# Issuing the first two gathers of expert rows one block earlier, in a hybrid decoder step with a hierarchical MoE

## The chip, the cores and the metric

One Trainium2 chip, one of its cores. The metric is the device time of one execution in microseconds (us); the time before is the median of three runs.

## What is computed

One decoder layer on 1024 prompt tokens and 8 x 4 sample tokens, 1056 rows of 1024 channels in float32. Three token mixers (gated DeltaNet, a spatial-gating MLP, RWKV-7) run on the normalised input and are projected back to the residual. Then comes the part that the change touches, a mixture of experts with routing for each token:

```python
def hier_moe(h, p):
    gl = h @ p['router_group_w'] + p['router_group_b']
    gsel = jnp.argmax(gl, axis=-1)
    gw = jnp.take_along_axis(jax.nn.softmax(gl, axis=-1), gsel[..., None], axis=-1)
    ...
    top_v, top_i = lax.top_k(el_sel, TOP_K_IN_GROUP)
    tw = jax.nn.softmax(top_v, axis=-1) * gw
    ...
    for e in range(N_EXPERTS):
        he = jax.nn.silu(h @ p['expert_w_gate'][e]) * (h @ p['expert_w_up'][e])
        y = y + gate[..., e:e + 1] * (he @ p['expert_w_down'][e])
```

with 16 experts of 512 hidden channels. A final RMSNorm ends the layer.

## The kernel before

The kernel is written by hand for each engine: every engine has its own list of instructions in a block, and the order between engines is made with semaphores. A block ends in a barrier of all engines. Three blocks follow one another: the mixers (up to L1340), `output_stage` (L2088: output projection, router, and the table that assigns rows to slots; in short the routing block), and `experts` (L3022).

The routing block writes the normalised rows to the DRAM tensor `h2_rows` and the residual to `sum_rows` (SyncE's queue, `out_rows`, L2210), and at its end the tables: TensorE builds a table of slots (L2603), VectorE copies it (L2975), TensorE spreads it (L2606), and VectorE turns it into `route.idx` (L2977, the row numbers of the first four slots), `route.token` (L2978, those of all slots) and `route.weight` (L2980). GpSimd's last instruction there is a product for the table (L2303). SyncE issues the weights of the first expert (L2240, L2242, 2 MB each for gate, up and down) and then waits until all rows of `h2_rows` and `sum_rows` have landed (L2243 to L2245).

In `experts` a slot is 32 rows of one expert. For each slot GpSimd gathers the rows with an indirect DMA into one of four ring buffers (`gather`, L3105; 128 partitions of 256 floats, 128 KB), copies them to `xg` (L3119) in `next_rows` (L3109), VectorE transposes them (`rows_T`, L3252) and scales them into `xT` (`channels`, L3259), TensorE multiplies by gate and up (`gate_up`, L3165), ScalarE applies silu (L3218), VectorE multiplies and transposes (`hidden`, L3263), TensorE multiplies by down (`down_before`, L3178), ScalarE weights the result (`rows_out`, L3220) and GpSimd adds it to `sum_rows` with an indirect DMA (`add_rows`, L3121). TensorE's order is gate_up of slot q, then down of slot q-1. Ahead of the first `gate_up` it runs sixteen products of the identity (L3168), which nothing reads. On SyncE the weights of the second expert wait for the first gather (L3085), those of the third for the first copy to `xg` (L3087). VectorE issues `channels` of slot 1 once `gate_up` of slot 0 has ended (L3283), and enters a loop with slot 2 (L3287), whose bound it loads from `route.first`.

GpSimd's order at the head of `experts` is: gathers of slots 0 and 1; for slot 0 the index copy and the copy to `xg`; gathers of slots 2 and 3; for slot 1 the index copy, the gather of slot 4 and the copy to `xg`; then slot 2 in the same way.

Of the kernel before, what the change touches and what calls it, by code (L numbers as in the profile page):

```python
# [17 lines left out]
ALU = mybir.AluOpType  # L18
# [3 lines left out]
P = 128  # L22
D = 1024
# [7 lines left out]
TILES = NT + 1  # L31
# [31 lines left out]
FIN_SEMS = "w x0 x1 x2 x3 x4 x5 x6 x7 x8 ones rstd y out".split()  # L63
# [2 lines left out]
GATE_DVE = {"inputs": 1, "ready": 2, "sums": 3, "decays": 4}  # L66
NEAR_OUT = {"rows_A": 16, "inverse_A": 32, "rows_C": 48, "inverse_C": 64}
ROWS_SLOT, SLOTS, RING = 32, 96, 4
RESIDUAL_AT, ROUTE_SIZE = 2496, 448
SPARE = ROWS_SLOT * RING  # L70
ROUNDS = (SLOTS + 1) // RING + 1
# [101 lines left out]
def build(nc, A, O, debug=None):  # L173
    with ExitStack() as root:
        root.enter_context(nc.allow_non_contiguous_dma(reason="small transposed parameters and state rows"))

        def sems(prefix, names):
            return Names(**{n: root.enter_context(nc.semaphore(prefix + n)) for n in names})

        s = Names(**{n: nc.alloc_semaphore(name="s_" + n) for n in SEMS})  # L180
        ps = root.enter_context(nc.psum_tensor("ps", [P, 8, 512], F32))
        C = Ctx(nc, root)
        m = Names()
# [27 lines left out]
        pre = [Q.sb(f"pre_{u}", P, 3 + SEQ + NB * (3 + TB)) for u in range(2)]  # L211
# [40 lines left out]
        gc_sample = nc.dram_tensor("sample_log_decay_rows", [H, NS], F32, kind="Internal").ap()  # L252
# [70 lines left out]
        def pbank(b):  # L323
# [3 lines left out]
        g = Names(qkv=qkv, zg=zg, ub=ub, cb=cb, lw=lw, bb=bb, kk=kk, vec=vec, g_all=g_all, beta_all=beta_all,  # L327
                            gcum=gcum, kdf=kdf, gl_all=gl_all, glS=glS)
        x_first = place("residual_first", RESIDUAL_AT + NT * D, P, D)
        early = sems("pre_", "zz z s w x0 out final".split())  # L330
# [3 lines left out]
        with nc.Block() as block:  # L334
# [656 lines left out]
            def _(dve):  # L991
# [347 lines left out]
                for j in range(1, 31):  # L1339
# [8 lines left out]
                      idx=F.sb("gather_rows", P, RING, dt=U32), exps=F.sb("choice_exps", P, TILES, NG + 1), valid=F.sb("valid_sample_row", P, 1),  # L1348
# [2 lines left out]
        h2_rows = nc.dram_tensor("h2_rows", [NTOK + SPARE, D], F32, kind="Internal").ap()  # L1351
        sum_rows = nc.dram_tensor("sum_rows", [NTOK + SPARE, D], F32, kind="Internal").ap()
        moe_sems = sems("e_", MOE_SEMS)
        output_stage(nc, A, O, sems("o_", TAIL_SEMS), early, moe_sems, ps, m, g, x_first, route, h2_rows, sum_rows, gc_sample)
        experts(nc, A, O, moe_sems, sems("f_", FIN_SEMS), ps, m, g, route, h2_rows, sum_rows)
        if debug:
            debug(nc, locals())

# [704 lines left out]

TAIL_SEMS = """zeros xo i4 gql mk mkc zt zc scan aex e123 krb krk eg kqd dtp dexp gA gAd kdc gC gCd tokc tt1 fl t1 yl ym wl tt2 X xq Xc xc vn pp vnew pc
o y on ysc yn oT bon yT sout tokm vm sc dS Sup dz zadd zdec zo zof st_out w x0 x1 wr wrn out x2 h2 h2p hT hTd h2o0 h2o1 lp lpc lg lgd rs chosen tot rank
exd ex row rw slot id table once xs xsT hTs sq4 sm4""".split()


def sample_views(g):
# [15 lines left out]
    return ub[:, 0:n * ROWS_SLOT].rearrange("p (a n) -> p a n", n=ROWS_SLOT), bb[:, 0:n * TABLE].rearrange("p (a n) -> p a n", n=TABLE)  # L2085


def output_stage(nc, A, O, s, pre, moe_sems, ps, m, g, x_first, route, h2_rows, sum_rows, gc_sample):  # L2088


    wo = g.qkv[:, 0:KD, 0:D]
# [12 lines left out]
    QD = D // 4  # L2104
    c4 = [slice(NS * c, NS * c + NS) for c in range(4)]
    W = NG + NE
    with ExitStack() as st:
        T = Ctx(nc, st)
# [85 lines left out]
        with nc.Block() as block:  # L2194
# [53 lines left out]
            def _(pool):  # L2248
# [52 lines left out]
                for c in range(2):  # L2301
                    of_c = slice(c * TILES, c * TILES + TILES)
                    pool.tensor_tensor(Aid[:, of_c, 0:ROWS_SLOT], Arow[:, of_c], behind[:], ALU.mult).then_inc(s.id, 1)  # L2303

            @block.tensor
            def _(pe):
# [424 lines left out]
            def _(dve):  # L2731
# [242 lines left out]
                dve.wait_ge(s.table, 1)  # L2974
                dve.tensor_copy(once, table).then_inc(s.once, 1)  # L2975
                dve.wait_ge(s.table, 2)
                dve.tensor_scalar(route.idx[:], table4[:, 0:RING], quad[:], None, ALU.add)  # L2977
                dve.tensor_scalar(route.token[:], table4, quad[:], None, ALU.add)  # L2978
                dve.wait_ge(s.table, 3)
                dve.tensor_copy(route.weight[:], table_w)  # L2980
# [38 lines left out]
    sp.dma_start(buf, A["expert_w_down"][0, e].rearrange("(k p) d -> p k d", p=P)).then_inc(sem, 16)  # L3019


def experts(nc, A, O, s, f, ps, m, g, route, h2_rows, sum_rows):  # L3022

# [2 lines left out]
    with ExitStack() as st:  # L3028
        T = Ctx(nc, st)
        QD, QF = D // 4, FF // 4  # L3030
        ring = [T.sb(f"gathered_{r}", P, QD) for r in range(RING)]
        idx, sidx = route.idx, T.sb("scatter_rows", P, RING, dt=U32)
        sum_of, other = T.sb("slot_sums", P, TABLE, dt=U32), T.sb("spare_rows_by_slot", P, TABLE)
        xg = T.sb("slot_quarters", P, QD)
# [15 lines left out]
        ssq = T.sb("final_ssq", P, 2, TILES)  # L3050
        pairs_of_tiles = [(t, min(t + 2, TILES)) for t in range(0, TILES, 2)]
        n = [P] * NT + [NS]
        quarter_rows, quarter_sums = (a.rearrange("t (c f) -> (t c) f", c=4) for a in (h2_rows, sum_rows))
        with nc.Block() as block:  # L3054
            def bound(eng, e):

# [9 lines left out]
            def more_rounds(eng):  # L3066
                return eng.value_load(route.first[0:1, NE + 3:NE + 4], min_val=2 * NE // RING - 1, max_val=ROUNDS - 1)
# [35 lines left out]
            @block.gpsimd  # L3103
            def _(pool):
                def gather(r):  # L3105
                    pool.indirect_dma_start(ring[r][:], None, quarter_rows,  # L3106
                                            bass.IndirectOffsetOnAxis(ap=idx[:, r:r + 1], axis=0)).then_inc(in_ring[r], 16)

                def next_rows(q, r, loads, copies):  # L3109

                    pool.wait_ge(in_ring[r], 16 * loads)
                    pool.wait_ge(s.xTp, q + 1)
                    if copies is not None:
                        pool.wait_ge(s.xg, q)
                        pool.wait_ge(s.ix, copies)
                    pool.tensor_copy(idx[:, r:r + 1], route.token[:, ds(q + RING, 1)]).then_inc(s.ix, 1)  # L3116
                    if copies is not None or r:
                        gather((r + RING - 1) % RING)
                    pool.tensor_copy(xg[:], ring[r][:]).then_inc(s.xg, 1)  # L3119
# [9 lines left out]
                    pool.indirect_dma_start(quarter_sums, bass.IndirectOffsetOnAxis(ap=sidx[:, r:r + 1], axis=0), y[r][:], None,  # L3129
                                            compute_op=ALU.add).then_inc(out_y[r], 16)  # L3130

                for r in range(2):
                    gather(r)
                next_rows(0, 0, 1, None)
                for r in range(2, RING):
                    gather(r)
                m = more_rounds(pool)
                for r in range(1, RING):
                    next_rows(r, r, 1, r)
                pool.wait_ge(s.st, 1)  # L3140
                for r in range(RING):
# [194 lines left out]
```

## Time and profile before

| | |
|---|---|
| median of three runs | 1231.99 us (1231.94 to 1236.54) |
| span of the profiled execution | 1232.2 us |
| TensorE busy | 1162.6 us, 94% of the span |
| GpSimd busy | 567.2 us, 46% |
| VectorE busy | 525.3 us, 43% |
| first gather issued / first slot's product starts | 808.31 / 814.09 us |

The span and the median agree within 0.3 us, so times read from the trace can be set against the median directly. In the rows below a time is counted from the start of the span. A row of the timeline has start, duration, engine, line, operation, tiles, count, and in brackets the idle time ahead of it and what ended that. PE is TensorE, PEld its weight load, DVE VectorE, ACT ScalarE, POOL GpSimd, SPq SyncE's queue.

### The profile page before, as it was taken

The numbers are of one execution on the slowest core, as the hardware profiler recorded it, in microseconds if no ns is written. First come the engines' busy times: TensorE is split into PE (matmuls) and PEld (weight loads), VectorE is DVE, ScalarE is ACT, GpSimd is POOL, SyncE is SP. The second block draws the span as 40 slices with busy tenths as digits, with TensorE's granted clock in tenths as the row PEclk, the third lists the DMA queues.
The fourth block names the chain that finished last, engine by engine and source line by source line (L and its number), as shares of the span: only waits on it lengthen the run. The fifth ranks groups of instructions, "written<-read, shape, count | busy, mean of one in ns | idle before, by whom it ended". The sixth has DMA issues, their size and how long they took to land. (4 is left out here: it accounts for less than half of the span.)

```text
span 1232.2 us, 31435 instructions
## 1 busy us (share of the span) xinstructions
PE 1162.6 (94%) x12690; PEld 830.3 (67%) x12690; DVE 525.3 (43%) x1250; ACT 336.9 (27%) x785; POOL 567.2 (46%) x821
## 2 busy tenths in 40 slices
PE   7999999999999999999999999689999999999990
PEld 6788878756656677787754545367777777777760
DVE  5466986644394425645523113532222222222223
ACT  5002012352441244564433222201111111111114
POOL 7512221110750248788632021046666666666661
PEclk9999999999999999999999999899999999999995
DMA  7401120134104110000075214499999897998838
GB/s 214 103 1 36 36 69 18 36 103 117 48 19 95 51 21 17 23 16 17 20 240 186 82 69 137 131 357 374 317 373 341 256 373 238 290 374 254 274 51 298
DMA packets 142874, 187.12 MB, mean 152 GB/s; under 512 B 39464, under 2 KB 89247, under 8 KB 142778
## 3 DMA queue, kind: packets, MB, share of 16 engines
q1 hardware_dynamic: 126010, 164.87, 39.6%
q0 software_dynamic: 15936, 20.57, 8.0%
q8 instruction: 69, 1.13, 0.4%
q10 hardware_dynamic: 832, 0.33, 0.1%
q14 instruction: 27, 0.22, 0.1%
HBM read 156.41 MB, written 29.32 MB: 151 GB/s over the span
## 5 line engine op out<-in xcount | busy, mean ns | idle before, releaser
L526 PE MATMUL ps<-hT,w_in 128*128 128x352 f32 (+1 forms) x624 | 192.6, 464 | 1.8 <-ACT cb L816 1.2
L526 PEld LDWEIGHTS ps<-hT,w_in 128*128 128x128 f32 x624 | 116.4, 190 | 66.5 <-issue 4.1
L3129 POOL DMA_INDIRECT sum_rows<-slot_out,scatter_rows x76 | 121.9, 1604 | 38.9 <-POOL scatter_rows L3128 26.1
L3261 DVE TENSOR_TENSOR slot_T<-slot_raw_T,vecs 128x256 f32<-128x256 f32 x75 | 32.8, 438 | 209.4 <-PE ps L3174 208.2
L3174 PE MATMUL ps<-qkv,slot_T 128*32 128x256 f32 x1920 | 109.9, 379 | 3.7 <-DVE slot_T L3261 2.5
L3174 PEld LDWEIGHTS ps<-qkv,slot_T 128*32 128x32 f32 x1920 | 74.8, 110 | 32.9 <-DVE slot_T L3261 4.8
L3106 POOL DMA_INDIRECT gathered<-h_rows,gather_rows x79 | 83.5, 1057 | 19.3 <-issue 12.2
L3218 ACT ACTIVATE slot_silu<-ps 128x128 f32<-128x128 f32 x77 | 21.5, 279 | 223.7 <-PE ps L3174 221.5
L3174 PE MATMUL ps<-cb,slot_T 128*32 128x256 f32 x1408 | 80.6, 379 | 0.0
L3174 PEld LDWEIGHTS ps<-cb,slot_T 128*32 128x32 f32 x1408 | 55.4, 110 | 20.5
L3224 ACT ACTIVATE slot_out<-ps,slot_weights 128x256 f32<-128x256 f32 x76 | 36.1, 475 | 112.6 <-PE ps L3185 112.6
L3185 PE MATMUL ps<-qkv,slot_hidden_T 128*32 128x256 f32 x960 | 58.1, 379 | 0.8 <-ACT slot_out L3224 0.8
L3116 POOL COPY gather_rows<-slot_rows 128x1 uint32 (+1 forms) x76 | 56.1, 738 | 5.3 <-DMA gathered<-h_rows,gather_rows 4.7
L3269 DVE STREAM_TRANSPOSE slot_hidden_T<-slot_hidden 128x128 f32<-128x128 f32 x74 | 23.1, 312 | 72.8 <-PE ps L3185 72.7
L2312 PE MATMUL ps<-qkv,zg 128*128 128x512 f32 x112 | 52.7, 614 | 1.2 <-DVE residual_first L2739 1.2
L1124 DVE SCALAR_TENSOR_TENSOR zg<-qkv,vecs,zg 128x1021 f32<-128x1021 f32 (+2 forms) x36 | 49.9, 1387 | 2.7
L3128 POOL COPY scatter_rows<-slot_sums 128x1 uint32 (+1 forms) x76 | 15.5, 204 | 76.1 <-ACT slot_out L3224 75.5
L3185 PEld LDWEIGHTS ps<-qkv,slot_hidden_T 128*32 128x32 f32 x960 | 37.7, 110 | 15.2 <-issue 1.3
L3185 PE MATMUL ps<-third_w_down,slot_hidden_T 128*32 128x256 f32 x704 | 42.6, 379 | 0.0
L3185 PE MATMUL ps<-zg,slot_hidden_T 128*32 128x256 f32 x704 | 42.6, 379 | 0.0
L110 POOL TENSOR_TENSOR step_A<-near_inverse_A 128x30 f32<-128x30 f32 (+14 forms) x30 | 22.0, 733 | 33.8 <-DMA near_inverse_A<-near_rows_A 29.4
L2312 PEld LDWEIGHTS ps<-qkv,zg 128*128 128x128 f32 x112 | 20.7, 195 | 25.0 <-issue 23.3
(765 smaller groups left out, 2369.7 us busy)
## 6 DMA issues: line engine op xcount, KB each, us to landing
qkv<-in_expert_w_gate SPq DMA_DIRECT2D x6, 2048.0 KB
qkv<-in_expert_w_up SPq DMA_DIRECT2D x6, 2048.0 KB
qkv<-in_expert_w_down SPq DMA_DIRECT2D x6, 2048.0 KB
cb<-in_expert_w_gate SPq DMA_DIRECT2D x5, 2048.0 KB
cb<-in_expert_w_up SPq DMA_DIRECT2D x5, 2048.0 KB
zg<-in_expert_w_down SPq DMA_DIRECT2D x5, 2048.0 KB
third_w_down<-in_expert_w_down SPq DMA_DIRECT2D x5, 2048.0 KB
w_in<-in_w_in SPq DMA_DIRECT2D x18, 512.0 KB, 5.1
```

Of the source, the lines that this page charges most:

```text
L110: eng.tensor_tensor(t, bc(x[:, 0:j, j], 2, n), bc(x[:, j, j + 1:32], 1, j), ALU.mult)
L526: last = pe.matmul(pbank(b)[:, c, 0:n], w[:, k, :], hT[:, k, c * CH:c * CH + n], start=(k == 0), stop=(k == KD - 1))
L1124: dve.scalar_tensor_tensor(acc[u][:, d:SEQ], x[:, 0:SEQ - d], wv, acc[u][:, d:SEQ], ALU.mult, ALU.add)
L2312: last = pe.matmul(ps[0:n, half, :], mix[k][:, where(i)], wo[:, k, half * 512:half * 512 + 512], start=(k == 0), stop=(k == KD - 1))
L3106: pool.indirect_dma_start(ring[r][:], None, quarter_rows, bass.IndirectOffsetOnAxis(ap=idx[:, r:r + 1], axis=0)).then_inc(in_ring[r], 16)
L3116: pool.tensor_copy(idx[:, r:r + 1], route.token[:, ds(q + RING, 1)]).then_inc(s.ix, 1)
L3129: pool.indirect_dma_start(quarter_sums, bass.IndirectOffsetOnAxis(ap=sidx[:, r:r + 1], axis=0), y[r][:], None, compute_op=ALU.add).then_in ...
L3174: last = pe.matmul(gu_bank[c4[c], 0:2 * QF].rearrange("p (x b d) -> p x b d", x=2, d=32), xT[:, k, :], of_quarter(by_block[u][k], c), star ...
L3185: last = pe.matmul(y_bank[c4[c], 0:QD], heT[:, c4[k]], wd[u][:, k, c * QD:c * QD + QD], start=(k == 0), stop=(k == 3))
L3224: act.activation(y[r][:], y_bank[:, 0:QD], ACT.Copy, scale=route.weight[:, ds(q, 1)]).then_inc(s.acc, 1)
L3261: dve.tensor_tensor(xT[:], xr[:], bc(nf, 2, ROWS_SLOT), ALU.mult).then_inc(s.xT, 1)
L3269: dve.transpose(heT[:], he[:]).then_inc(s.hT, 1)
```

## The change

GpSimd gets the gathers of slots 0 and 1 as its last instructions in the routing block. It waits there for the landed rows of `h2_rows` and `sum_rows` (the same three counts for which SyncE waits at L2243 to L2245) and, with a new semaphore `gidx`, for `route.idx`. The ring buffers are placed at a fixed address, so that both blocks can name them. In `experts` GpSimd no longer issues these two gathers, and its order becomes: for slot 0 the index copy and the copy to `xg`; gather of slot 2; for slot 1 the index copy and the copy to `xg`; gathers of slots 3 and 4; then the bound of its loop, and slot 2.

```diff
+RING_AT = 14736
+        ring = [place(f"gathered_{r}", RING_AT + r * D // 4, P, D // 4) for r in range(RING)]
@@ output_stage, GpSimd, behind L2303
+                pool.wait_ge(s.h2o0, 16 * ((TILES + 1) // 2))
+                pool.wait_ge(s.h2o1, 16 * (TILES // 2 + 3))
+                pool.wait_ge(s.xo, 16 * (TILES + 2 + 3))
+                pool.wait_ge(s.gidx, 1)
+                for a, landed in enumerate((moe_sems.r0, moe_sems.r1)):
+                    gather_slot(pool, ring, route.idx, h2_rows, a, landed)
@@ output_stage, VectorE
-                dve.tensor_scalar(route.idx[:], table4[:, 0:RING], quad[:], None, ALU.add)
+                dve.tensor_scalar(route.idx[:], table4[:, 0:RING], quad[:], None, ALU.add).then_inc(s.gidx, 1)
+def gather_slot(pool, ring, idx, h2_rows, r, landed):
+    pool.indirect_dma_start(ring[r][:], None, h2_rows.rearrange("t (c f) -> (t c) f", c=4),
+                            bass.IndirectOffsetOnAxis(ap=idx[:, r:r + 1], axis=0)).then_inc(landed, 16)
@@ experts
-        ring = [T.sb(f"gathered_{r}", P, QD) for r in range(RING)]
@@ experts, GpSimd
-                for r in range(2):
-                    gather(r)
                 next_rows(0, 0, 1, None)
+                gather(2)
+                pool.wait_ge(in_ring[1], 16)
+                pool.wait_ge(s.xTp, 2)
+                pool.wait_ge(s.xg, 1)
+                pool.wait_ge(s.ix, 1)
+                pool.tensor_copy(idx[:, 1:2], route.token[:, 1 + RING:2 + RING]).then_inc(s.ix, 1)
+                pool.tensor_copy(xg[:], ring[1][:]).then_inc(s.xg, 1)
+                gather(3)
+                gather(0)
+                m = more_rounds(pool)
                 for r in range(2, RING):
-                    gather(r)
-                m = more_rounds(pool)
-                for r in range(1, RING):
                     next_rows(r, r, 1, r)
```

## Rows read from the trace of the kernel before

**Rows 1.** The page, busy time of TensorE: us, share, instructions.
```profile
PE 1162.6 (94%) x12690; PEld 830.3 (67%) x12690; DVE 525.3 (43%) x1250; ACT 336.9 (27%) x785; POOL 567.2 (46%) x821
```

**Rows 2.** Waits of TensorE from 822 to 1200: total, times, longest.
```profile
PE ps L3185 <- ACT slot_out L3224: 0.8, 1, 0.8
PE ps L3174 <- DVE slot_hidden L3265: 0.3, 1, 0.3
```

**Rows 3.** The chain that ended last, in order of time: start, us, what.
```profile
807.45 0.86 issue
...
813.26 6.69 DMA gathered<-h_rows,gather_rows
...
829.71 3.45 PE ps L3174 x64
...
1192.31 3.45 PE ps L3174 x64
...
1224.65 2.05 DVEq L3054
```

**Rows 4.** Timeline from the end of the routing block to slot 2.
```profile
806.66 0.22 DVE L2977 TENSOR_SCALAR gather_rows<-ps,column_group 128x4 uint32<-128x4 f32 x1 [0.56 <-PE ps L2606]
...
807.03 0.26 DVE L2980 COPY slot_weights<-ps 128x104 f32<-128x104 f32 x1
...
807.74 3.81 PE L3168 MATMUL ps<-ident 128*128 128x128 f32 x32 [0.89 <-PEq L2194]
...
808.31 1.11 POOL L3106 DMA_INDIRECT gathered<-h_rows,gather_rows  x1 [5.98 <-POOLq L2194]
...
809.72 0.97 POOL L3106 DMA_INDIRECT gathered<-h_rows,gather_rows  x1 [0.30 <-issue]
812.54 0.37 SPq L2999 DMA_DIRECT2D cb<-in_expert_w_gate  x1
...
812.71 0.39 POOL L3119 COPY slot_quarters<-gathered 128x256 f32<-128x256 f32 x1
...
813.26 0.98 POOL L3106 DMA_INDIRECT gathered<-h_rows,gather_rows  x1 [0.16 <-issue]
...
813.61 0.42 DVE L3261 TENSOR_TENSOR slot_T<-slot_raw_T,vecs 128x256 f32<-128x256 f32 x1
...
814.09 3.68 PE L3174 MATMUL ps<-qkv,slot_T 128*32 128x256 f32 x64 [2.54 <-DVE slot_T L3261]
...
816.83 0.41 POOL L3119 COPY slot_quarters<-gathered 128x256 f32<-128x256 f32 x1
...
818.16 0.28 DVE L3265 TENSOR_TENSOR slot_hidden<-slot_silu,ps 128x128 f32<-128x128 f32 x1
...
818.59 3.66 PE L3174 MATMUL ps<-qkv,slot_T 128*32 128x256 f32 x64 [0.82 <-DVE slot_hidden L3265]
...
823.31 0.67 DVE L3261 TENSOR_TENSOR slot_T<-slot_raw_T,vecs 128x256 f32<-128x256 f32 x1 [1.12 <-issue]
...
824.33 3.66 PE L3174 MATMUL ps<-qkv,slot_T 128*32 128x256 f32 x64 [0.35 <-DVE slot_hidden L3265]
```

**Rows 5.** Waits of SyncE's queue from 800 to 830: total, times, longest.
```profile
SPq L2194 <- PEq L2194: 9.2, 1, 9.2
```

**Rows 6.** Stretches: PE, PEld, DVE, ACT, POOL busy (instructions), clock, DMA share, GB/s.
```profile
648.00:649.00 1.00, 1.00 (x11) 1.00 (x9) 1.00 (x4) 0.00 (x0) 0.60 (x4) 0.89 0.08 22
649.00:650.00 1.00, 1.00 (x7) 1.00 (x6) 0.19 (x2) 0.00 (x0) 0.74 (x3) 0.50 0.13 37
...
652.00:653.00 1.00, 1.00 (x3) 0.38 (x2) 0.00 (x0) 0.93 (x5) 1.00 (x2) 0.90 1.04 296
...
812.00:813.00 1.00, 0.00 (x0) 0.00 (x0) 0.00 (x0) 0.00 (x0) 0.42 (x2) 1.00 0.03 8
```

**Rows 7.** DMA queue of GpSimd, 811 to 812: packets, MB, share of the engines.
```profile
q0 software_dynamic: 78, 0.24, 65.2%
```

**Rows 8.** Timeline of TensorE at the barrier ahead of the routing block.
```profile
647.60 2.53 PE L2401 MATMUL ps<-ident,lw 128*128 128x128 f32 x16 [1.92 <-PEq L1345]
```

More of the change, by code:

```diff
@@ L1353, in build @@
         moe_sems = sems("e_", MOE_SEMS)
-        output_stage(nc, A, O, sems("o_", TAIL_SEMS), early, moe_sems, ps, m, g, x_first, route, h2_rows, sum_rows, gc_sample)
-        experts(nc, A, O, moe_sems, sems("f_", FIN_SEMS), ps, m, g, route, h2_rows, sum_rows)
+        ring = [place(f"gathered_{r}", RING_AT + r * D // 4, P, D // 4) for r in range(RING)]
+        output_stage(nc, A, O, sems("o_", TAIL_SEMS), early, moe_sems, ps, m, g, x_first, route, h2_rows, sum_rows, gc_sample, ring)
+        experts(nc, A, O, moe_sems, sems("f_", FIN_SEMS), ps, m, g, route, h2_rows, sum_rows, ring)
         if debug:
@@ L2065 @@
 o y on ysc yn oT bon yT sout tokm vm sc dS Sup dz zadd zdec zo zof st_out w x0 x1 wr wrn out x2 h2 h2p hT hTd h2o0 h2o1 lp lpc lg lgd rs chosen tot rank
-exd ex row rw slot id table once xs xsT hTs sq4 sm4""".split()
+exd ex row rw slot id table once xs xsT hTs sq4 sm4 gidx""".split()
 def sample_views(g):
@@ L2085, in row_choice_views, with output_stage @@
     return ub[:, 0:n * ROWS_SLOT].rearrange("p (a n) -> p a n", n=ROWS_SLOT), bb[:, 0:n * TABLE].rearrange("p (a n) -> p a n", n=TABLE)
-def output_stage(nc, A, O, s, pre, moe_sems, ps, m, g, x_first, route, h2_rows, sum_rows, gc_sample):
+def output_stage(nc, A, O, s, pre, moe_sems, ps, m, g, x_first, route, h2_rows, sum_rows, gc_sample, ring):
     wo = g.qkv[:, 0:KD, 0:D]
@@ L3019, in load_down, with experts @@
     sp.dma_start(buf, A["expert_w_down"][0, e].rearrange("(k p) d -> p k d", p=P)).then_inc(sem, 16)
-def experts(nc, A, O, s, f, ps, m, g, route, h2_rows, sum_rows):
+def gather_slot(pool, ring, idx, h2_rows, r, landed):
+    pool.indirect_dma_start(ring[r][:], None, h2_rows.rearrange("t (c f) -> (t c) f", c=4),
+                            bass.IndirectOffsetOnAxis(ap=idx[:, r:r + 1], axis=0)).then_inc(landed, 16)
+def experts(nc, A, O, s, f, ps, m, g, route, h2_rows, sum_rows, ring):
     with ExitStack() as st:
@@ L3052, in experts @@
         n = [P] * NT + [NS]
-        quarter_rows, quarter_sums = (a.rearrange("t (c f) -> (t c) f", c=4) for a in (h2_rows, sum_rows))
+        quarter_sums = sum_rows.rearrange("t (c f) -> (t c) f", c=4)
         with nc.Block() as block:
@@ L3105, in gather @@
                 def gather(r):
-                    pool.indirect_dma_start(ring[r][:], None, quarter_rows,
-                                            bass.IndirectOffsetOnAxis(ap=idx[:, r:r + 1], axis=0)).then_inc(in_ring[r], 16)
+                    gather_slot(pool, ring, idx, h2_rows, r, in_ring[r])
                 def next_rows(q, r, loads, copies):
```

## The prediction, made before the changed kernel was run

> **What bounds the kernel now.** I read the busy shares first: TensorE is busy for 1162.6 of 1232.2 us, so only a place where it pauses can give anything back [rows 1]. Next I read which pauses are left in the expert stage. From 822 to 1200 TensorE waits twice, 0.3 us ahead of slot 2 and 0.8 us at the very end [rows 2]. In between the chain repeats one step, from 829.71 to 1192.31 in 70 steps, so 5.18 us a slot with nothing between them [rows 3]. From slot 2 on the stage is a fixed train of matmuls, and behind the last one comes a tail to the end of the span at 1224.65 + 2.05 us and what follows it [rows 3] that the change doesn't touch. So the whole effect of the change is one number: how far the start of slot 2's product, now at 824.33, moves. Slots 0 and 1 carry fixed work, so this is the start of slot 0's product (814.09), plus the pauses ahead of slots 1 and 2, 0.82 and 0.35 us [rows 4]. A shift of 0.5% would be 6.2 us, about what a measurement of this kernel can tell from no change. All pauses from the barrier to slot 2 that this head has are of that order: 0.89 + 2.54 + 0.82 + 0.35 = 4.6 us [rows 4]. So a gain that can be told is excluded by the size of the head.
>
> **Moving the two gathers.** Now the barrier opens when VectorE's last copy has ended at 807.03 + 0.26 = 807.29, and TensorE's identity products begin 0.45 us later, at 807.74 [rows 4]. GpSimd's first gather follows at 808.31, of which 0.86 us is issue after the barrier [rows 3, 4]. In the changed kernel it can go once route.idx is there, at 806.66 + 0.22 = 806.88 [rows 4]. The new wait has nothing behind it on GpSimd but the gathers and the barrier. What GpSimd needs between that wait and the gather the trace doesn't show. The bounds are the 0.30 us between the first two gathers and the 0.86 us behind the barrier [rows 3, 4]. I take 0.40, nearer to the first, since the engine has been standing in this block since its last product (idle for 5.98 us [rows 4]): first gather 807.3 to 808.4, second 808.7 to 809.7, with the durations 1.11 and 0.97 and the gap 0.30 [rows 4]. That is 1.0 us earlier than now.
>
> The waits for landed rows cost nothing: SyncE waits for the same counts and then stood at the barrier for 9.2 us [rows 5], so they were met some 9 us ahead. The new increment on VectorE's instruction I cost at nothing.
>
> **What the move costs: the barrier.** Now GpSimd is at the barrier early and VectorE comes last. With the gathers in the block GpSimd comes last, at 809.7 instead of 807.29, and everybody starts 2.4 us later. For ScalarE's table load, VectorE's setup and SyncE that is covered, as they then wait for the first gather anyway. TensorE's sixteen identity products are the exception: they stand ahead of slot 0's product in TensorE's order. They take 3.81 us [rows 4], now run from 807.74 to 811.55, and have 2.54 us of pause behind them [rows 4], which hides a delay of that size. In the changed kernel they begin at 809.7 + 0.45 = 810.15 and end at 813.96. With the bounds of the gap (0.30 and 0.86) the end is 813.8 to 814.4.
>
> Is the first slot's data there by then? The first gather now lands 4.23 us after its start (808.31 to 812.54, where SyncE's queue starts the load that waits for it [rows 4]). It runs beside the first expert's weights. From 812 on the DMA moves 8 GB/s, so both had landed [rows 6]. From 811 to 812 GpSimd's queue moved 0.24 MB, nearly both gathers of 128 KB [rows 7], so the second landed with the first. Starting 1.0 us earlier, and with the same bytes to share the engines with, the first gather lands at 811.5, and no later than about 812.5, when all of it is through. From landing to the end of the scaled rows it takes 813.61 + 0.42 - 812.54 = 1.49 us [rows 4]: 813.0, at most 814.0. So the identity products end last, or level, and **slot 0's product starts at about 814.0 instead of 814.09: -0.1 us, between -0.3 and +0.3.** The gather is 1.0 us earlier and next to nothing of it arrives.
>
> **The copy of slot 1 ahead of the gathers of slots 3 and 4.** Now slot 1's copy ends at 816.83 + 0.41 = 817.24 [rows 4]; in the new order it stands behind one gather instead of three, and would end near 814. But the pause ahead of slot 1's product isn't ended by it: scaling slot 1's rows waits for the end of slot 0's product, as xT is one buffer, and the product itself is released by VectorE's slot_hidden, 818.16 + 0.28 = 818.44 [rows 4], which hangs on silu of slot 0. Both start at the end of slot 0's product at 817.77. The 0.82 us stays: **nothing gained.** What hides the copy is slot 0's product of 3.68 us.
>
> **Slot 2.** Its pause of 0.35 us comes from the gather of slot 2: it is issued at 813.26, lands 6.69 us later [rows 3], the copy and the transpose follow, and VectorE, which enters its loop after this, scales the rows at 823.31 instead of at the end of slot 1's product at 822.25 [rows 4]. The new order issues it directly behind slot 0's copy, as before, and that copy hangs on the first landing, 1.0 us earlier. The second expert's weights, with which it shares the engines, hang on the same landing and come 1.0 us earlier too, so the 6.69 us should hold. Rows of slot 2 scaled 1.0 us earlier are enough to close the pause: **-0.35 us** (bounds: 0 and -0.35, as nothing is left in it beyond that). Slots 3 and 4 have a whole step of 5.18 us more for their gathers, which are issued no later than now (copy and gathers sum to the same on GpSimd).
>
> **The pause that the barrier leaves on TensorE.** The same delay has a second price. TensorE's last product of the routing block ends 0.89 us ahead of 807.74, at 806.85 [rows 4]; it would now stand still until 810.15, 3.3 us in place of 0.9. Two rows tell what a pause of that size does to the granted clock. At the barrier of the block before, TensorE paused for 1.92 us up to 647.60 [rows 8]; the clock then fell from 1.00 to 0.50, the lower of the two levels (1.2 instead of 2.4 GHz), though matmuls were running again, and came back in 652 to 653 [rows 6]. Summed over the stretches (0.11 + 0.50 in three of them, of which one stands there, + 0.10) that cost 1.7 us of TensorE's work. In the pause of 2.54 us behind the identity products, in contrast, it stayed at 1.00 [rows 4, 6]. The new pause is longer than both, so I take the fall as the likelier, with the price between 1.7 us (all of the low stretch under matmuls, as at 648) and 1.0 (the new pause is 1.4 us longer than that one; if so much of the low stretch lies inside it, where it costs nothing, half of 1.4 is saved), and without a fall 0. I take **+1.4 us**. It falls on the identity products and slot 0, and both are on the path.
>
> The Trainium skill, "TensorE: Matmul & The Clock Gate", section "HAM oscillation — how this bites in real kernels", speaks against the change: a wait between two bursts of matmuls returns the array to half clock, and the next burst starts cold. By that rule the fall comes and the sum is the one below; by the row of the harmless pause alone it would be -0.45. The trace agrees with the rule at 648, with 0.50, and doesn't at 812, with 1.00.
>
> The sum is -0.1 - 0.35 + 1.4 = **+0.95 us**, from +0.35 (-0.3 - 0.35 + 1.0) to +2.0 (+0.3 + 0 + 1.7). Against the span of 1232.2 and the median of 1231.99 that is 1232.9 us: no change that can be told.
>
> **Rivals.**
>
> The clock holds (chance 0.25). As in the pause of 2.54 us [rows 4], the pause passes and the identity products run in 3.81 us. Then the sum is -0.45: 1231.5, not slower than before. For it speaks that this pause too lies between two short bursts as that one does; against it that it is longer.
>
> The gain arrives (chance 0.07). If GpSimd's instruction is over for the barrier before its record ends, the barrier opens up to some 0.9 us sooner than I have it, and the identity products are out of the way by 813.1; then the rows at 813.0 decide: -1.0 - 0.35 = -1.35, so 1230.6, if the shorter pause leaves the clock alone. Against it: the second gather on GpSimd begins only after the first one's record has ended [rows 4].
>
> The barrier waits for the gathers' data (chance 0.15, and this is the case that ends clearly slower). If closing the block drains GpSimd's DMA as well, the barrier opens at the landing, at about 812.3, in place of 809.7. The identity products then start at 812.75 and would end at 816.55: +2.5, less 0.35. The pause is then 5.9 us, and with the clock fallen (+1.4) it makes +3.55, so 1235.5; 1234.1 without. It decides from the point where the barrier opens later than 810.2, at which the identity products end 0.35 us behind 814.09 even at full clock. For it speaks only that nothing in this trace has such a gather in flight at a block's end.
>
> That the change does not do what it says, with the gathers issued no earlier because code is fetched late, is the upper bound of the gap above (0.86 us) and inside my own range.
>
> **How the numbers follow.** My forecast has 0.50; its own range is 1232.3 to 1234.0. The rivals have 0.25, 0.07 and 0.15, and 0.03 is for the unforeseen. The range from 1231.0 to 1235.7 takes in the forecast, the clock that holds and the barrier on data; outside stay the gain that arrives and the unforeseen. None of the cases reaches 6.2 us on either side: faster by over 0.5% 0.02, slower by over 0.5% 0.03, within it 0.95.
>
> **What would show it.** In the profile of the changed kernel: the first gather at about 807.3 and the identity products at about 810.1, with GpSimd as the last at the barrier; a granted clock of 0.50 in some stretch between 809 and 815 and identity products of 4.8 to 5.5 us instead of 3.81; slot 0's product released by the end of the identity products and no longer by slot_T; the pause ahead of slot 1 still 0.8 us, the one ahead of slot 2 gone; 5.18 us a slot after that. I'm wrong if the identity products still begin near 807.7, if the clock stays at 1.00, or if a pause ahead of slot 1 or 2 grows.

## The result, and the profile after

The changed kernel takes 1237.39 us (median of 7 runs, 1236.98 to 1239.26) against 1231.99 (7 runs, 1231.36 to 1236.54): a ratio of 1.0037, with a 95% interval of 1.0025 to 1.0048. That is within the 0.5% bound, but 5.4 us longer, and above the range of the prediction, which ended at 1235.7.

The page, busy times [rows 1]; the waits of TensorE from 822 to 1200 [rows 2]; the waits of SyncE's queue [rows 5]:

```profile
PE 1162.9 (94%) x12690; PEld 831.7 (67%) x12690; DVE 526.9 (43%) x1250; ACT 336.7 (27%) x785; POOL 566.1 (46%) x821
```
```profile
PE ps L3190 <- DVE slot_hidden L3281: 0.8, 1, 0.8
```
```profile
SPq L2196 <- PEq L2196: 15.2, 1, 15.2
```

TensorE's busy time as a whole is the same to 0.3 us, but two differences nearly cancel in it. The identity products take 1.88 us longer after the change (the table below). Against that, the first two groups of products of the routing block took 2.53 us [rows 8] and 4.73 us in the kernel before, and take 1.94 and 3.60 us now, 1.72 us less, before the change has any effect:

```profile
649.92 4.73 PE L2312 MATMUL ps<-qkv,zg 128*128 128x512 f32 x8
```
```profile
647.44 1.94 PE L2409 MATMUL ps<-ident,lw 128*128 128x128 f32 x16 [1.91 <-PEq L1346]
649.21 3.60 PE L2320 MATMUL ps<-qkv,zg 128*128 128x512 f32 x8
```

So the loss is in part time in which TensorE stands still, and in part products at a lower clock. SyncE now stands at the barrier for 15.2 us instead of 9.2. The one wait left to TensorE in that window is the one ahead of slot 1, which is later now and so falls into it; the pause ahead of slot 2 is gone, and the wait at the very end (0.8 us, unchanged) has moved out of the window.

The timeline from the end of the routing block to slot 2 [rows 4]:

```profile
804.86 0.63 PE L2615 MATMUL ps<-r_place,s_k_windows 128*128 128x104 f32 x2
805.11 0.22 DVE L2985 TENSOR_SCALAR gather_rows<-ps,column_group 128x4 uint32<-128x4 f32 x1 [0.85 <-PE ps L2614]
...
806.23 1.11 POOL L3031 DMA_INDIRECT gathered<-h_rows,gather_rows  x1 [5.74 <-DVE gather_rows L2985]
...
807.65 0.97 POOL L3031 DMA_INDIRECT gathered<-h_rows,gather_rows  x1 [0.30 <-issue]
...
811.78 0.37 SPq L3007 DMA_DIRECT2D cb<-in_expert_w_gate  x1
...
811.99 5.69 PE L3184 MATMUL ps<-ident 128*128 128x128 f32 x32 [6.49 <-PEq L2196]
...
813.68 0.42 DVE L3277 TENSOR_TENSOR slot_T<-slot_raw_T,vecs 128x256 f32<-128x256 f32 x1
...
817.61 3.66 PE L3190 MATMUL ps<-qkv,slot_T 128*32 128x256 f32 x64
...
822.10 3.66 PE L3190 MATMUL ps<-qkv,slot_T 128*32 128x256 f32 x64 [0.84 <-DVE slot_hidden L3281]
...
827.28 3.66 PE L3190 MATMUL ps<-qkv,slot_T 128*32 128x256 f32 x64
```

GpSimd's second issue is over at 807.65 + 0.97 = 808.62. TensorE's identity products begin only at 811.99, 3.4 us later, and until shortly before that no engine has an instruction on record: all stand at the barrier. Stretches of this time [rows 6] (PE, PEld, DVE, ACT, POOL busy, clock, DMA share, GB/s):

```profile
649.00:650.00 1.00, 1.00 (x6) 0.60 (x5) 0.03 (x1) 0.59 (x2) 0.75 (x3) 1.00 0.17 36
...
788.00:789.00 1.00, 0.00 (x0) 0.00 (x0) 0.84 (x8) 0.60 (x2) 0.00 (x0) 0.81 0.00 0
...
806.00:807.00 1.00, 0.00 (x0) 0.00 (x0) 0.00 (x0) 0.00 (x0) 0.77 (x1) 0.50 1.04 418
...
809.00:810.00 1.00, 0.00 (x0) 0.00 (x0) 0.00 (x0) 0.00 (x0) 0.00 (x0) 0.50 0.96 369
810.00:811.00 1.00, 0.00 (x0) 0.00 (x0) 0.00 (x0) 0.00 (x0) 0.00 (x0) 0.50 0.21 78
811.00:812.00 1.00, 0.01 (x1) 0.04 (x1) 0.13 (x3) 0.21 (x1) 0.00 (x0) 0.50 0.00 0
...
816.00:817.00 1.00, 1.00 (x11) 1.00 (x11) 0.00 (x0) 0.00 (x0) 0.87 (x1) 1.00 1.03 403
```

What ends between 808.6 and 812 is the DMA: the engines are full up to 810, with the first expert's weights and the gathers, and empty in 811 to 812. GpSimd's own queue (packets, MB, share of the engines), from 809.5 to 811.0 in steps of 0.5 us:

```profile
q0 software_dynamic: 40, 0.13, 67.5%
...
q0 software_dynamic: 34, 0.07, 35.6%
...
q0 software_dynamic: 4, 0.01, 4.5%
```

From 811.0 on it has none. Its last packet runs shortly before 811.0, and the identity products start 1.0 to 1.2 us behind that. The clock is at 0.50, the lower level (1.2 GHz), all through it. At 649, where it was at 0.50 before, it is at 1.00.

To compare executions I count from the end of `route.idx` (806.88 before, 805.33 after). Columns: start and length of the identity products, starts of slots 0, 1 and 2.

| | identity at | length | slot 0 | slot 1 | slot 2 |
|---|---|---|---|---|---|
| before | 0.86 | 3.81 | 7.21 | 11.71 | 17.45 |
| after | 6.66 | 5.69 | 12.28 | 16.77 | 21.95 |

The barrier opens 5.80 later; 2.54 of that falls into the old pause behind the identity products; these take 1.88 longer; 5.80 - 2.54 + 1.88 = 5.14, and slot 0 is 5.07 late. Slot 1 follows at the same distance. Slot 2 follows slot 1 0.56 closer, so it is 4.50 us late. From slot 2's start to the end of the span it is 407.87 us before and 408.44 after; 4.50 + 0.57 = 5.1 of the 5.4 us. (Over the profiles of all kernels here this last stretch varies from 407.2 to 410.3, so one span alone is worth little below 2 us.)

### The profile page after: what moved, and what is told of

It is laid out like the page before. It is cut to its first block and busy times, and to the rows that moved or that the text cites. A ratio compares the mean times of both kernels' runs of the same rounds, so it can differ in the third digit from the quotient of the medians.

```text
span 1235.7 us, 31437 instructions
## 1 busy us (share of the span) xinstructions
PE 1162.9 (94%) x12690; PEld 831.7 (67%) x12690; DVE 526.9 (43%) x1250; ACT 336.7 (27%) x785; POOL 566.1 (46%) x821
## 5 line engine op out<-in xcount | busy, mean ns | idle before, releaser
L3201 PEld LDWEIGHTS ps<-qkv,slot_hidden_T 128*32 128x32 f32 x960 | 37.7, 110 | 15.2 <-issue 1.3
L832 ACT ACTIVATE qkv<-zg 128x1056 f32<-128x1056 f32 x12 | 13.0, 1083 | 86.4 <-DVE zg L1126 86.4
```

Of the source, the lines that this page charges most:

```text
L3201: last = pe.matmul(y_bank[c4[c], 0:QD], heT[:, c4[k]], wd[u][:, k, c * QD:c * QD + QD], start=(k == 0), stop=(k == 3))
```

## The experiments

**Theory:** the barrier at the end of a block holds until the data of GpSimd's DMA has landed, so the loss comes from the move, with the order of the copies indifferent. **Rivals:** the new order costs the time; the barrier waits for the issue plus a fixed price; the identity products alone are the loss.

**The two halves alone.** First, of the changed kernel, only the new order, with the two gathers left in `experts`:

```diff
 # output_stage, GpSimd
-                for a, landed in enumerate((moe_sems.r0, moe_sems.r1)):
-                    gather_slot(pool, ring, route.idx, h2_rows, a, landed)
 # experts, GpSimd
+                for r in range(2):
+                    gather(r)
                 next_rows(0, 0, 1, None)
                 gather(2)
```


> Only the second half of the change: the gathers of slots 0 and 1 stand at the head of the experts block as in the kernel before, then the new order (slot 1's copy ahead of the gathers of slots 3 and 4). Times below count from the end of the instruction that writes route.idx; in the kernel before the identity products begin at +0.86, slot 0's product at +7.21 and slot 2's at +17.45 us, in the changed one at +6.66, +12.28 and +21.95. Theory (the loss comes from the barrier that now waits for the gathers): all as before or up to 0.6 us better at slot 2, +16.9 to +17.5, so 1231.4 to 1232.0 us. Rival (the new order itself costs, because slot 3's and 4's gathers come later): slot 2's product at +19 or later, 1234 us or more.

Then only the move, with the old order of copies and gathers behind it:

```diff
                 next_rows(0, 0, 1, None)
-                gather(2)
...
-                gather(3)
-                gather(0)
+                for r in range(2, RING):
+                    gather(r)
```


> Only the first half of the change: the gathers of slots 0 and 1 at the end of the routing block, the old order behind them. Theory (barrier): identity products at +6.7 from route.idx, slot 0's product at about +12, as in the changed kernel, 1237 to 1238 us. Rival (the order costs): identity products may be late, but the time is back within 1.5 us of 1232.

The order alone: 1232.86 against 1232.97 us, ratio 1.0001 (0.9992 to 1.0010). In its trace slot 2 starts at +17.96, 0.5 us later than in the kernel before and later than expected, with a pause of 0.55 us ahead of it; the time shows nothing of this. The move alone: 1238.69, ratio 1.0049 (1.0034 to 1.0065). Identity products of the second, in its timeline:

```profile
813.28 5.58 PE L3177 MATMUL ps<-ident 128*128 128x128 f32 x32 [6.01 <-PEq L2196]
```

That is +6.18 behind `route.idx`; slot 2 starts at +21.37. As far as the times can tell, the loss is the move, all of it.

**What the barrier waits for.** The order of before, and as GpSimd's last instruction in the routing block a plain copy from DRAM to DRAM, which nothing reads: 32 KB in one kernel, 2 MB in the other. The issue costs GpSimd the same, the data doesn't.

```diff
+                pool.wait_ge(s.gidx, 1)
+                pool.dma_start(probe[0:16, :], A["expert_w_gate"][0, NE - 1, 0:16, :]).then_inc(moe_sems.pr, 16)
```


> The kernel before (both gathers in the experts block, old order) with one more DMA issued by GpSimd as its last instruction of the routing block, once route.idx is there: a plain copy of 32 KB from DRAM to a scratch tensor in DRAM that nothing reads. Theory (the barrier waits until the data of GpSimd's DMAs has landed): it opens shortly (0.5 to 1 us) after this copy has landed, which should be 2 to 4 us after its issue; identity products at +4 to +6. Rival A (a fixed price at the block's end for an engine that has issued DMAs, 2.9 us behind the last issue as in the changed kernel): identity products 3.3 to 3.5 us after the end of the issue, here and with the large copy alike. Rival B (the barrier waits only for the issue): identity products 0.5 us behind the issue.

> The same with a copy of 2 MB instead of 32 KB. Theory (landed data): the copy needs 5 us at the 400 GB/s that the trace shows and shares with the first expert's weights, so the barrier opens 8 to 14 us after the issue and the time grows by about 6 to 12 us over the kernel before. Rival A (fixed price): identity products as far behind the issue as with 32 KB, within 0.3 us. Rival B: 0.5 us behind the issue.

Timeline of the small copy's kernel, and of the large one's:

```profile
808.23 0.22 DVE L2982 TENSOR_SCALAR gather_rows<-ps,column_group 128x4 uint32<-128x4 f32 x1 [0.85 <-PE ps L2611]
...
808.75 0.60 POOL L2308 DMA_DIRECT2D probe_rows<-in_expert_w_gate  x1 [5.14 <-DVE gather_rows L2982]
...
814.08 6.08 PE L3177 MATMUL ps<-ident 128*128 128x128 f32 x32 [5.46 <-PEq L2197]
814.64 1.07 POOL L3028 DMA_INDIRECT gathered<-h_rows,gather_rows  x1 [5.29 <-POOLq L2197]
...
817.62 0.37 SPq L3004 DMA_DIRECT2D cb<-in_expert_w_gate  x1
```
```profile
807.37 0.60 POOL L2308 DMA_DIRECT2D probe_rows<-in_expert_w_gate  x1 [5.14 <-DVE gather_rows L2982]
...
817.52 5.06 PEld L3177 LDWEIGHTS ps<-ident 128*128 128x128 f32 x32 [10.54 <-issue]
817.55 5.22 PE L3177 MATMUL ps<-ident 128*128 128x128 f32 x32 [10.31 <-PEq L2197]
```

DMA issues of the same two kernels (KB, us from issue to landing; the larger has no KB):

```profile
probe_rows<-in_expert_w_gate POOLq DMA_DIRECT2D x1, 32.0 KB, 4.8
```
```profile
probe_rows<-in_expert_w_gate POOLq DMA_DIRECT2D x1, 9.7
```

Both issues last 0.60 us. The landings are at 808.75 + 4.8 = 813.55 and 807.37 + 9.7 = 817.07, and the identity products follow 0.53 and 0.48 us behind them. So the barrier follows the landing, and neither the issue nor a fixed price. In the five kernels with identity products behind a held barrier (the changed one, the move alone, both copies, and the half move below) these products start 0.9 to 1.3 us behind the last packet of GpSimd's queue. It isn't any DMA: in the kernel before the barrier had opened by 807.74 [rows 4], and a stretch after that shows the weights that SyncE issued still coming in at 401 GB/s:

```profile
808.00:809.00 1.00, 1.00 (x11) 1.00 (x11) 0.68 (x3) 0.83 (x1) 0.69 (x1) 1.00 1.01 401
```

SyncE's weights alone do not hold the barrier. With GpSimd's transfers out, the weights end within 0.8 us of GpSimd's data in all five, so whether the barrier then waits for them too isn't shown, nor which instruction waits. In the small copy's kernel the weights are through when the first gather is issued; it lands 817.62 - 814.64 = 2.98 us after its start, against 4.23 before. 1238.95 and 1242.21 us are the times of one execution each.

**Half of the move.** Only slot 0's gather goes into the routing block:

```diff
-                for a, landed in enumerate((moe_sems.r0, moe_sems.r1)):
-                    gather_slot(pool, ring, route.idx, h2_rows, a, landed)
+                gather_slot(pool, ring, route.idx, h2_rows, 0, moe_sems.r0)
```


> The changed kernel with only slot 0's gather in the routing block; slot 1's stands at the head of the experts block. If the barrier waits for the data of what GpSimd has in flight, one gather is let through as late as its own landing, 2.9 to 4.2 us after its start at +0.9 from route.idx: the barrier opens at +3.8 to +5.1 and the identity products begin at +4.3 to +5.6 instead of +6.66; the slot's product follows them, at about +10 to +11. If two gathers held the barrier through GpSimd's own work on them (1.4 us each), it would be +5.2, so this run alone parts the two poorly; it is to say what half of the move costs: 1234 to 1236.5 us.

One execution, 1237.0 us; identity products at +5.84 instead of +6.66, slot 0 at +11.96, slot 2 at +21.67. All of this is later than was expected. Half of the data gives back 0.28 us at slot 2; of the 0.82 us at the barrier a part is spread between executions, as the move alone, with both gathers, had its identity products at +6.18. GpSimd's last packet runs 0.2 to 0.8 us behind the last one of the weights, with one gather as with two (the changed kernel, the move alone). This speaks for the weights ahead of the gather, and not its size, as what sets the landing; the runs without these weights, below, test it.

**The identity products.** In the changed kernel, once moved ahead of the barrier (into another bank of PSUM), once removed, since nothing reads them:

```diff
                 pe.matmul(table_w, by_group(i4w), once, start=True, stop=True).then_inc(s.table, 1)
+                for k in range(16):
+                    pe.matmul(ps[:, 6, 0:P], m.ident[:], m.ident[:], start=True, stop=True)
@@ experts (this part alone in the second kernel)
-                        for k in range(16):
-                            pe.matmul(ps[:, 7, 0:P], m.ident[:], m.ident[:], start=True, stop=True)
```


> The changed kernel with the sixteen identity products moved ahead of the barrier: they follow the last table product in the routing block (into a PSUM bank that is free there) and none stands in the experts block. They now run in the pause that the barrier leaves on TensorE. Theory (the barrier waits for the gathers' data, and what it costs comes through the identity products behind it, late by 5.8 us and at half clock): the barrier stays at about +6.2 us from route.idx, slot 0's product starts when its rows are ready, near +8.8 (as slot_T ended in the changed kernel) instead of +12.28, and slot 2's at about +18.7 instead of +21.95; the granted clock is 1.00 when slot 0 starts; 1233.5 to 1235 us. Rival (the loss lies behind the barrier in GpSimd, the copies or the loads): slot 0 and slot 2 gain less than 1 us on the changed kernel, over 1236.5.

> The changed kernel without the identity products (nothing reads them). It parts the two prices, their place behind the barrier and the clock: slot 0's product again starts at about +8.8 from route.idx, but TensorE has stood still since route.idx, so slots 0 and 1 run at 0.50 for some 3.4 to 4 us and lose 1.7 to 2 us: slot 2's product at +20 to +20.5, and 1235 to 1236.5 us. Theory: 1.5 to 2 us above the run with the products ahead of the barrier. If the clock does not matter: equal to that run within 0.5 us.

Timelines of the first and of the second:

```profile
805.44 5.33 PE L2617 MATMUL ps<-ident 128*128 128x128 f32 x32
...
813.94 3.66 PE L3189 MATMUL ps<-qkv,slot_T 128*32 128x256 f32 x64 [3.18 <-DVE slot_T L3276]
```
```profile
813.64 5.97 PE L3187 MATMUL ps<-qkv,slot_T 128*32 128x256 f32 x64 [8.22 <-DVE slot_T L3274]
```

Moved ahead: 1236.35 against 1233.61, ratio 1.0019 (1.0008 to 1.0030). Removed: 1237.32, ratio 1.0022 (1.0011 to 1.0034). In both, slot 0 starts at +8.4 to +8.5 instead of +12.28. In the changed kernel itself slot 0's rows are ready at 813.68 + 0.42 = 814.10 and its product starts at 817.61, so some 3.5 us of the 5.07 were the identity products behind the late barrier, and 1.6 the barrier's own (in these two executions it opened some 0.5 us earlier, and 1.2 to 1.3 remain). Removing them moves the low clock into slot 0's product, 5.97 us instead of 3.66. Moving them ahead avoids that, but slot 2 is still at +19.42, as its gather now leaves a pause ahead of it:

```profile
824.89 3.66 PE L3189 MATMUL ps<-qkv,slot_T 128*32 128x256 f32 x64 [1.07 <-DVE slot_hidden L3280]
```

Both times lie above what was expected, and their intervals overlap, so the price of the clock in slot 0, 0.96 us at slot 2 in the traces (+20.38 against +19.42), isn't told by the times.

**What the first landing hangs on.** If the weights ahead of the gathers set the landing, the cure is on SyncE: keep the order-only kernel, and issue the first expert's down weights (2 MB) only behind the first gather's landing. Then three variations: the fetch of all later weights held until slot 2's gather has landed; only the second expert's; both steps, down behind gather 0 and the second expert behind gather 2.

```diff
@@ output_stage, SyncE (first, second and fourth kernel)
-                load_down(sp, A, wd[0], 0, moe_sems.d0)
@@ experts, SyncE, first kernel (fourth: a wait for in_ring[2] ahead of load(1))
                 sp.wait_ge(in_ring[0], 16)
+                load_down(sp, A, wd[0], expert_at(0), in_d[0])
                 load(1)
@@ second kernel: as the first, with
-                sp.wait_ge(in_ring[0], 16)
+                sp.wait_ge(in_ring[2], 16)
@@ third kernel: this wait alone, load_down stays in output_stage
```


> The order of the experts block as in the change, the gathers at its head as in the kernel before, and the first expert's down weights (2 MB) issued by SyncE after the first gather has landed instead of ahead of the barrier. It asks whether the first gathers' landing, 4.2 us after the issue, is set by the weights beside them: in the run with the 32 KB copy, with no weights in flight, the first gather landed 2.98 us after its issue. Theory: landing at +4.4 from route.idx instead of +5.7, rows of slot 0 at +5.9; then the identity products decide (+4.7 at full clock, up to +7.5 at half): slot 0 at +5.9 to +7.5, slot 2 0 to 1 us ahead of the kernel before: 1231 to 1232.5 us. Rival (the weights do not matter): landing stays at +5.5 or later.

> The run with the later down weights, but SyncE waits for the gather of slot 2 (not of slot 0) before it issues the first expert's down weights and then the second expert's. There slot 0 started 1.3 us earlier than in the kernel before and slot 2 only 0.2, as slot 2's gather, beside all these loads, landed 7.7 us after its issue and left a pause of 1.22 us. Theory (slot 2's gather is held up by the loads that the first landing lets go): it now lands some 3 us after its issue, the pause ahead of slot 2 goes to 0, slot 2's product starts at +15.6 to +16.2 from route.idx (17.45 in the kernel before) as long as the identity products run at full clock: 1.0 to 1.9 us better than the kernel before, ratio 0.9975 to 0.9990. Rival (a new wait: the down weights arrive too late for slot 0's down product at +15): a pause ahead of that product and nothing gained.

> The order-only kernel in which SyncE issues the second expert's weights after slot 2's gather has landed instead of slot 0's; the first expert's down weights stay where they were. One change against the order-only run, to see whether the new order does what it is meant to once slot 2's gather is free of the loads. Theory: slot 0's product as there (+7.2 to +7.5 from route.idx), the pause ahead of slot 2, 0.55 us there, goes to 0; 0.5 us better than the order-only run, which is too little to be told by the time. Rival: the pause stays, so it is not the loads.

> A version meant to be better than the kernel before: gathers at the head of the experts block in the new order, the first expert's down weights after the first gather's landing, the second expert's weights after slot 2's gather has landed. Theory (what bounds this head is what stands in the DMA queue ahead of each gather): first landing at +4.4 from route.idx, slot 0's product at +5.9 if the identity products run at full clock (+7.0 to +7.5 if not), slot 2's gather beside 2 MB only and landed before slot 1's product has ended, so no pause ahead of slot 2 and its product at +15.6 to +17.2 (17.45 in the kernel before, 21.95 in the changed one); slot 0's down product, at about +14, does not wait for its weights. 1.0 to 1.9 us better than the kernel before, ratio 0.9975 to 0.9992. Rival: the pause only moves on to slot 3 or 4, whose gathers now stand beside the second expert's weights: no better than the run with the later down weights alone, 0.9984.

The slots count from the end of `route.idx`, in one profiled execution of each kernel.

| | time, before | ratio (interval) | slot 0 | slot 1 | slot 2 |
|---|---|---|---|---|---|
| down behind gather 0 | 1232.51, 1233.61 | 0.9984 (0.9975 to 0.9993) | 5.90 | 10.40 | 17.22 |
| all behind gather 2 | 1234.19, 1232.70 | 1.0009 (0.9999 to 1.0020) | 6.01 | 10.77 | 20.17 |
| second expert behind gather 2 | 1233.01, 1232.70 | 0.9998 (0.9985 to 1.0011) | 7.41 | 11.90 | 17.08 |
| both steps | 1232.99, 1234.00 | 0.9997 (0.9986 to 1.0007) | 5.88 | 10.37 | 16.43 |

Timeline of the first, and the waits of TensorE in the second:

```profile
807.63 1.11 POOL L3024 DMA_INDIRECT gathered<-h_rows,gather_rows  x1 [5.99 <-POOLq L2196]
...
810.56 0.37 SPq L3020 DMA_DIRECT2D qkv<-in_expert_w_down  x1
...
812.11 3.66 PE L3186 MATMUL ps<-qkv,slot_T 128*32 128x256 f32 x64 [1.24 <-DVE slot_T L3273]
...
823.43 3.66 PE L3186 MATMUL ps<-qkv,slot_T 128*32 128x256 f32 x64 [1.22 <-DVE slot_hidden L3277]
```
```profile
PE ps L3197 <- DMA qkv<-in_expert_w_down: 2.6, 1, 2.6
```

Without weights ahead of it the gather lands 2.93 us after its start and slot 0 begins 1.3 us earlier. That is what the change was meant to bring, and GpSimd stays where it was. Most of it is given back ahead of slot 2, whose gather now runs beside 2 MB more: pause 1.22 instead of 0.35 us. Holding all weights until that gather has landed makes the down product wait 2.6 us for its weights. Holding the second expert's alone closes the pause ahead of slot 2. Both steps start slot 2 1.02 us earlier than in the kernel before, though slot 0's down product there waits 0.65 us for its weights; 1 us lies within the interval of that comparison. The first version is measured 0.16% faster than before, the best here; its trace shows only 0.23 us of that at slot 2, and the both-steps version, 1.02 us earlier in the trace, is not measurably faster. So where the rest of that 0.16% comes from is open; it is also the best of four versions, and chance may have a part in it.

No run has the gathers in the routing block and the down weights out of their way. An estimate from these rows, for one gather: it starts at +0.90, lands 2.93 us later, and the identity products follow 0.53 us behind, at +4.4; at full clock they end at +8.2, behind the +7.21 of the kernel before. So the move would not pay then either; with the identity products ahead of the barrier as well it is untested.

**Filling TensorE's pause** ahead of the table products with 14 products of the identity, in the order-only kernel, to hold the clock up there:

```diff
                 ranks_last()
+                for k in range(14):
+                    pe.matmul(ps[:, 1, 0:P], m.ident[:], m.ident[:], start=True, stop=True)
```


> The order-only kernel with fourteen identity products more in the routing block, in TensorE's pause of 7.3 us ahead of the table products (nothing reads them). It asks what the low clock costs before the barrier and in the identity products behind it: in the profile of the order-only run the clock stood at 0.50 until 812 and those products took 6.63 us in place of 3.81. Theory (the clock is a price of its own here): the table products run at 1.00, route.idx is there up to 1 us earlier, the identity products take 3.8 us and never decide; 0.5 to 2 us less than the order-only run, 1230.5 to 1232 us, and less spread between executions. Rival (the pause is too long to be bridged or the products delay the table): same or slower.

1234.2 against 1233.61, ratio 1.0002 (0.9991 to 1.0012): nothing. The first half of the table products ran at full clock (1.08 us for 18), behind a wait of 2.82 us for VectorE; then TensorE waited 0.94 us for VectorE again, the clock fell, and the second half took 1.94 us. `route.idx` came no earlier, and the identity products took 6.68 us.

## Why the prediction was wrong

**The step that failed** is the barrier: "GpSimd comes last, at 809.7", the end of the second issue. By it the identity products were to start at 810.15, 3.27 us behind `route.idx`; they start 6.66 us behind it. The barrier follows the landing of GpSimd's data instead, shown by the two copies of different size. The Trainium skill, "Perfetto Trace Analysis", section "DMA Instruction — SWDGE (GPSIMD)", says that the end of such a record is the end of writing descriptors and not of moving data; the trace agrees, with records over at 808.62 and most of the 0.26 MB of GpSimd's queue moved after 809. I read the record's end as the end of what GpSimd owes the barrier. The mechanism stood among the rivals, with a chance of 0.15. All that was said for it was that no gather in the trace of before is in flight at a block's end, so that the trace could not speak against it either; this should have been a reason to give it more.

**Its price** was too low as well: +3.55, measured +4.50. The rival had the landing at 812.3, a little earlier than the 812.54 of the kernel before. Counted from `route.idx` it comes later: identity products at 811.99 - 805.33 = +6.66, where that rival had 812.75 - 806.88 = +5.87: 0.8 us missed. The clock's term was 1.4 and the identity products alone took 1.88 more: 0.5 missed. Slot 2 gained 0.2 more than taken.

**The sum's base.** The sum was added to the median (1231.99 + 0.95 = 1232.9), which is right for a difference. What is wrong is the reason given ahead of the prediction for setting trace and median against each other, that span and median agree within 0.3 us. The span leaves out what lies around it: the changed kernel's profiled execution has a span of 1235.7 and a time of 1237.43, 1.7 us more, and so have the others. The profiled execution of before thus took about 1233.9 (an estimate), nearly 2 us above the median; its low clock from about 648.8 to 652.2 [rows 6], absent in the profile after, cost about that. So the agreement was a coincidence. The prediction also took 6.2 us as about the least that can be told from no change; the interval here, 1.0025 to 1.0048, tells 5.4.

**The gap on GpSimd**, taken as 0.40, is 806.23 - 805.33 = 0.90, above its upper bound. The plain copy, behind the same wait, starts 0.30 us after `route.idx` (808.75 - 808.45). So the 0.86 us seen behind the barrier [rows 3] need not be a price of the barrier: the first indirect gather behind a wait pays it inside the block as well. Why it does isn't shown; the gather stands behind three more waits, long met, than the copy.

**The clock.** Forecast was a fall caused by the longer pause. The identity products did run at 0.50, but the fall was older: the clock is at 0.81 in 788 to 789 and at 0.50 from there to 815, long ahead of the barrier. That the stretch of the forecast, 809 to 815, reads 0.50 is luck. In the kernel before, too, it had fallen ahead of the table products, but was back by their end:

```profile
792.00:793.00 1.00, 0.80 (x4) 0.80 (x4) 0.85 (x7) 0.00 (x0) 0.00 (x0) 0.57 1.03 406
...
806.00:807.00 1.00, 0.69 (x4) 0.52 (x4) 0.44 (x3) 0.00 (x0) 0.00 (x0) 1.00 1.04 406
```

What decides whether it comes back in time is open. The order-only kernel, with a pause of only 0.76 us, has identity products of 6.63 us, and of the seven kernels whose barrier isn't held the profiles show both: 3.81 us in three, 5.16 to 6.68 in four. There the longer run is nearly hidden: the order-only kernel's slot 0 starts at +7.53, 0.32 late. So the term's cause was wrong: the late barrier used up the pause that covers a low clock. The Trainium skill, "TensorE: Matmul & The Clock Gate", section "HAM oscillation — how this bites in real kernels", has a long enough wait between two bursts start the next one cold. The held barrier can't bear that out, as the clock read 0.50 ahead of the wait already; the 3.18 us of the kernel with the products moved ahead left it at 1.00 (slot 0 in 3.66 us). Nor does the row at 648, which the prediction took as agreeing: the products start at 647.60, the stretch 648 to 649 still reads 0.89 [rows 6, 8], and the clock falls while they run.

**What held:** nothing gained from the order by itself (ratio 1.0001); the pause ahead of slot 1 stays, 0.84 against 0.82, and it is still VectorE's slot_hidden that ends it; 5.18 us a slot from there; slot 0 is released by the end of the identity products and no longer by slot_T; the effect stays below 0.5%.

**What held by luck:** the pause ahead of slot 2 is gone, but not by the gather issued 1.0 us earlier, as forecast. Slot 2's gather starts at 812.77 - 805.33 = +7.44 against 813.26 - 806.88 = +6.38 before, 1.06 us later, since the copy ahead of it waits for the barrier. It is in time because slots 0 and 1 are about 5 us late. Where they are not, the new order leaves the pause or makes it longer: 0.55 us in the order-only kernel, 1.07 with the identity products ahead of the barrier, 1.22 with the later down weights.

## What to carry to other kernels

Before moving an engine's last work ahead of a barrier, ask what that barrier waits for: here GpSimd's transfers held every engine until their data had landed, while SyncE's alone did not. In these runs the earlier issue brought no earlier landing, as megabytes stood ahead of it in the DMA engines; moving those transfers did (slot 0 1.3 us earlier), though little of it reached slot 2. And a pause that looks free may be cover for something else, here for products at half the clock.

## What was not expected of the hardware

The barrier holds for GpSimd's own transfers (0.5 us behind the landings at 4.8 and 9.7 us after the issue), not for SyncE's weights alone. A gather of 128 KB lands 2.7 to 3.0 us after its start with little beside it in the engines, 4.2 us beside the first expert's weights (3.8 to 4.5 in three other kernels), and 6.7 to 8.0 us with the second expert's weights issued beside it. The first indirect gather of a block starts 0.9 us behind the wait or the barrier that releases it, a plain copy 0.3 us; a gather later in `experts` starts 0.5 us behind the copy it waits for, or less.
